# Casts of the attention's end moved to ScalarE, expert outputs scaled and stored by GpSimd, two passes and SyncE stores in the tail

## Chip, cores and metric

The kernel runs on one core of one Trainium2 chip. The metric is the device time of one launch in microseconds (us), lower is better. In the text PE is TensorE, DVE is VectorE, ACT is ScalarE, POOL is GpSimd and SP is SyncE.

## What is computed

One layer of a hybrid backbone, 512 latent tokens behind 256 context tokens, D = 1024, all in fp32. Three mixers (pooling, a two-way mLSTM, a two-way state-space scan) read one input projection; their branches are gated, summed and projected. Then comes a mixture of 32 experts (top 1 of 4 groups, top 2 of 8 in it), and a final RMSNorm:

```python
def mlstm_out(h, o, norm_g):
    hn = h * lax.rsqrt(jnp.mean(h * h, axis=-1, keepdims=True) + EPS)
    hn = hn.reshape(b, l, D_MLSTM) * norm_g.astype(F32)
    return (jax.nn.sigmoid(o.astype(F32)) * hn).astype(o.dtype)
...
    def expert_block(args):
        xblk, e = args
        a = jax.nn.silu(xblk @ w_gate[e]) * (xblk @ w_up[e])
        return a @ w_down[e]
    yb = lax.map(expert_block, (xb, block_expert)).reshape(cap, d)
    y = jax.ops.segment_sum(yb * buf_w[:, None].astype(yb.dtype), buf_tok, ...)
...
    xl = xl + mod_l[5] * hier_moe(hl, *moe_w)
    return rmsnorm(xl, g_final)
```

`mod_l[5]` is a row of 1024 numbers, the same for all tokens.

## The kernel before, in words

The program is written out by hand for five engines; each has its own list of instructions, run in order, and they meet at semaphores. Large products are done in three fp32r passes: a matrix is split in a rounded high part and the rest. VectorE makes the high parts (`high_weights`, L1560, 128x1024 of a weight chunk; `high_operand`, L1564, 128x512 of an operand), GpSimd subtracts them from the whole to get the low parts (`low_weights`, L563, and `low_operand`, L570), and `tile_w3` (L881) multiplies high by high, high by low and low by high. A tile of `tile_w3` waits for `w_lo` of its weight unit, and the projection `o` as a whole for `op_lo` at 8, the eight low parts of the hidden state. Weight chunks of 2 MB come over SyncE's queue into two ring slots.

**Attention** (the mLSTM). Per head h, `score` on TensorE (L944) makes six banks of scores, ScalarE copies them (L1372) and makes the decays by exponentials (`exps`, L1383 to L1389) from `mrow`, a row of maxima that GpSimd broadcasts over the partitions by a DMA (L637), and from `diag`, two masked copies of it (L644). VectorE multiplies decays and scores (`weights`, L1739), TensorE weighs the values (`weigh`, L957) in three banks in turn, and VectorE divides and adds (`outputs`, L1748 to L1755), which frees the banks (`av_read`). VectorE's order is `weights(h, 0)`, `outputs(h - 1, 1)`, `weights(h, 1)`, `outputs(h, 0)`; for the last head, eight `high_operand` and four `high_weights("o")` stand ahead of `outputs(3, 0)`. GpSimd does the low parts of both only behind all its broadcasts and masks.

**Experts.** All tokens of an expert are gathered into blocks of 64 by one-hot matmuls (L1198); a table in memory says how many blocks each expert has, and each engine runs a dynamic loop over experts and blocks. In a block: gate and up projections (L1220), ScalarE copies half of the gate product (`gate_low`, L1523), VectorE adds the halves (L2097), ScalarE applies Silu (L1526), VectorE multiplies by up (L2100), TensorE transposes (L1227), VectorE copies (`aT`, L2104), and TensorE projects down (L1237). The result lies in two halves of partitions: ScalarE copies one (`y_low`, L1532), VectorE adds the other (`y_sb`, L2109, `y_ok2`), and ScalarE's queue stores the block to `y_scr` (L1534). Before it overwrites `y_low` ScalarE waits for the store of the block before (`y_out`). `match_rows` (L2064) and `fill_onehot` (L2071) on VectorE prepare the one-hot matrix of a block two ahead. Expert weights, 6 MB each, come over SyncE's queue into six slots of 2 MB (two experts); a slot is loaded again when its product is done (L549).

**Tail.** When all stores are in, ScalarE signals `blocks_done` (L1537); GpSimd broadcasts the modulation row `mod_out` and `g_final` (L758, L759) and gathers the two expert rows of each token with eight indirect DMAs (L762). VectorE makes four passes a tile (L2124 to L2127: first weight, second weight, modulation, residual), ScalarE squares and takes the root (L1540, L1541), VectorE scales (L2117), and GpSimd's queue stores the four tiles (L767).

## Time and profile before

| | us |
|---|---|
| median of 3 runs (lowest, highest) | 1759.5 (1753.38, 1759.99) |
| the profiled execution's own time | 1758.86 |
| its span in the trace | 1757.0 |
| TensorE busy | 1565.6 (89%) |
| VectorE busy | 861.4 (49%) |
| GpSimd busy | 482.2 (27%) |
| ScalarE busy | 415.2 (24%) |
| attention (first score to first `o` matmul) | about 269 to 403 |
| expert loop | about 1228 to 1712 |

The span runs from the first to the last instruction of the trace, and the sum in the prediction is made against this one execution. Busy times of the engines overlap; what counts is what an engine that sets the end waits for, so stretches and waits are read, not totals. In rows of the timeline the bracket at the end is the time in which the engine sat idle before the instruction, and what ended it. "xN" merges N instructions in a row.

### The profile page before, as it was taken

The numbers are of one execution on the slowest core, as the hardware profiler recorded it, in microseconds if no ns is written. First come the engines' busy times: TensorE is split into PE (matmuls) and PEld (weight loads), VectorE is DVE, ScalarE is ACT, GpSimd is POOL, SyncE is SP. The second block draws the span as 40 slices with busy tenths as digits, with TensorE's granted clock in tenths as the row PEclk, the third lists the DMA queues.
The fourth block names the chain that finished last, engine by engine and source line by source line (L and its number), as shares of the span: only waits on it lengthen the run. The fifth ranks groups of instructions, "written<-read, shape, count | busy, mean of one in ns | idle before, by whom it ended". The sixth has DMA issues, their size and how long they took to land.

```text
span 1757.0 us, 25046 instructions
## 1 busy us (share of the span) xinstructions
PE 1565.6 (89%) x9869; PEld 1042.1 (59%) x9870; DVE 861.4 (49%) x1274; ACT 415.2 (24%) x818; POOL 482.2 (27%) x322
## 2 busy tenths in 40 slices
PE   4999998959999898888699999893999999999990
PEld 2688544748788785555578858762444444444440
DVE  2898402663436684447945863517333333333335
ACT  2432104322001123631200110025222222222221
POOL 2333201153643223333664554716000000000002
PEclk8899999979999998889889999996999999999995
DMA  9212512001221213319112412604999999999964
GB/s 324 92 48 96 144 48 84 12 1 48 96 96 48 97 49 144 135 59 333 48 48 96 168 50 97 240 29 116 377 429 428 429 429 428 429 429 429 429 253 173
DMA packets 66941, 329.95 MB, mean 188 GB/s; under 512 B 3868, under 2 KB 4236, under 8 KB 53824
## 3 DMA queue, kind: packets, MB, share of 16 engines
q1 hardware_dynamic: 58320, 292.56, 42.2%
q0 software_dynamic: 5504, 27.76, 4.6%
q10 hardware_dynamic: 3056, 8.79, 1.3%
q8 instruction: 41, 0.67, 0.2%
q14 instruction: 20, 0.16, 0.0%
HBM read 311.98 MB, written 17.13 MB: 187 GB/s over the span
## 4 chain that ended last, share of the span: by engine, by line
PE 75%; DVE 9%; DMA 9%; ACT 3%; issue 2%; POOL 1%; SPq 1%; ACTq 0%; DVEq 0%; POOLq 0%
PE bank L881 36%; PE bank L1220 9%; DMA arena<-in_w_exp_up_dram 6%; PE bank L1237 5%; PE bank L925 5%; PE bank L1198 4%; PE bank L957 3%; PE bank L1029 3%; PE bank L944 2%; DMA arena<-in_w_ada_dram 2%; PE bank L1227 1%; ACT arena L1434 1%; PE bank L1051 1%; PE bank L791 1%; PE bank L1132 1%
## 5 line engine op out<-in xcount | busy, mean ns | idle before, releaser
L563 POOL TENSOR_TENSOR ring_low<-arena,w_high 128x1024 fp32r<-128x1024 f32 x104 | 263.4, 2536 | 329.2 <-DVE w_high L1560 329.1
L1220 PE MATMUL bank<-arena 128*64 128x512 f32 x1056 | 234.0, 593 | 7.8 <-DMA arena<-in_w_exp_up_dram 6.3
L881 PE MATMUL bank<-hT_low,w_high 128*128 128x512 f32 x576 | 227.1, 394 | 0.0
L1560 DVE CAST w_high<-arena 128x1024 fp32r<-128x1024 f32 x104 | 95.7, 927 | 189.7 <-PE bank L881 138.7
L1220 PEld LDWEIGHTS bank<-arena 128*64 128x64 f32 x1056 | 75.1, 137 | 160.6 <-issue 146.6
L881 PE MATMUL bank<-h_high,w_high 128*128 128x512 f32 x384 | 152.0, 396 | 0.6 <-DVE arena L1785 0.6
L881 PE MATMUL bank<-h_high,ring_low 128*128 128x512 f32 x384 | 150.2, 391 | 0.0
L758 POOL DMA_DIRECT2D arena<-mod_scr x1 | 0.6, 566 | 498.9 <-ACT ms L1537 498.9
L1673 DVE SCALAR_TENSOR_TENSOR arena<-arena,vec 128x512 f32<-128x512 f32 (+1 forms) x156 | 133.5, 856 | 5.5
L1198 PEld LDWEIGHTS bank<-arena 128*128 128x128 bf16 x3264 | 103.3, 99 | 41.6 <-issue 41.6
L881 PEld LDWEIGHTS bank<-hT_low,w_high 128*128 128x128 f32 x576 | 110.1, 191 | 22.4 <-issue 0.2
L1198 PE MATMUL bank<-arena 128*128 128x64 bf16 x3264 | 107.8, 194 | 14.6 <-DVE arena L2071 14.6
L1237 PE MATMUL bank<-arena 128*64 128x512 f32 x528 | 120.6, 598 | 0.0
L2109 DVE TENSOR_TENSOR arena<-bank,arena 64x512 f32<-64x512 f32 x66 | 42.3, 678 | 121.6 <-ACT arena L1532 121.6
L957 PE MATMUL bank<-arena 128*128 128x257 f32 x288 | 69.2, 403 | 23.8 <-DVE arena L1753 19.2
L1313 ACT ACTIVATE arena<-bank 128x512 f32<-128x512 f32 (+1 forms) x52 | 35.7, 692 | 211.3 <-PE bank L881 211.3
L925 PE MATMUL bank<-arena 128*128 128x512 f32 x192 | 82.8, 593 | 0.0
L881 PEld LDWEIGHTS bank<-h_high,ring_low 128*128 128x128 f32 x384 | 72.6, 189 | 15.5
L881 PEld LDWEIGHTS bank<-h_high,w_high 128*128 128x128 f32 x384 | 72.7, 189 | 15.3 <-issue 0.8
L957 PEld LDWEIGHTS bank<-arena 128*128 128x128 f32 x288 | 58.1, 203 | 36.1 <-DVE arena L1753 20.4
L881 PE MATMUL bank<-br_high,w_high 128*128 128x512 f32 x192 | 74.7, 389 | 0.0
L881 PE MATMUL bank<-br_high,ring_low 128*128 128x512 f32 x192 | 74.7, 389 | 0.0
(405 smaller groups left out, 2625.4 us busy)
## 6 DMA issues: line engine op xcount, KB each, us to landing
arena<-in_w_exp_gate_dram SPq DMA_DIRECT2D x32, 2048.0 KB, 17.2
arena<-in_w_exp_up_dram SPq DMA_DIRECT2D x32, 2048.0 KB, 19.9
arena<-in_w_exp_down_dram SPq DMA_DIRECT2D x32, 2048.0 KB, 18.3
arena<-in_w_in_dram SPq DMA_DIRECT2D x22, 2048.0 KB, 7.7
arena<-in_w_ada_dram SPq DMA_DIRECT2D x12, 2048.0 KB, 9.4
arena<-in_w_branch_dram SPq DMA_DIRECT2D x6, 2048.0 KB, 8.0
y_scr<-arena ACTq DMA_DIRECT2D x33, 256.0 KB, 7.8
arena<-a_scr POOLq DMA_DIRECT2D x4, 2048.0 KB, 9.3
```

Of the source, the lines that this page charges most:

```text
L563: g.tensor_tensor(raw_tile(u, ring_low), raw_tile(u), w_high[u % NHI].bitcast(f32), ALU.subtract).then_inc(w_lo, 1)
L881: ins = mm(bk(gi)[:, 0:n_tok], a[:, k, :], b, start=k + j == 0, stop=(k, j) == (KT - 1, 2))
L925: ins = mm(bk(gi)[:, :], tok, ring[n % NW][:, k, :], start=k == 0, stop=k == KT - 1)
L957: ins = mm(bank[(4, 6, 7)[n % 3]][:, 0:HD + 1], attn[u % 2][:, cc, P * i:P * i + P], vone[:, cc, (HD + 1) * h:(HD + 1) * (h + 1)], start=j ...
L1029: ins = mm(bk(gi)[:, :], hT[:, k, P * i:P * i + P], ring[n % NW][:, k, :], start=k == 0, stop=k == KT - 1)
L1198: ins = mm(bank[(0, 5)[half]][:, BS * (m % 4):BS * (m % 4) + BS], part[:, i, P * m:P * m + P], onehot[:, i, :], start=i + j == 0, stop=(i, ...
L1220: ins = mm(bank[1 + j][at:at + BS, :], xg[:, k, :], w[:, k, :], start=k < 2, stop=k >= KT - 2)
L1237: ins = mm(bank[3 + half][BS * odd:BS * odd + BS, :], aT[:, f + odd, :], w[:, f + odd, 512 * half:512 * half + 512], start=f == 0, stop=f ...
L1313: A(o, i_, ACT.Copy).then_inc(act_read, 1)
L1560: v.tensor_copy(w_high[u % NHI], raw_tile(u)).then_inc(w_hi, 1)
L1673: ins = v.scalar_tensor_tensor(a, src[:, j:j + w], tap(j), a, ALU.mult, ALU.add)
L2109: v.tensor_tensor(y_sb[0:BS, 512 * half:512 * half + 512], bank[3 + half][0:BS, :], y_low[0:BS, 512 * half:512 * half + 512], ALU.add).the ...
```

## The change

- VectorE no longer casts the hidden state (`h_high1`) at the end of attention: ScalarE does, behind its last exponentials. The first four `o` weight casts stand ahead of attention on VectorE, and their low parts ahead of the broadcasts on GpSimd.
- In the expert loop GpSimd multiplies each block of y by the modulation row and stores it. `y_scaled` orders multiplication, a small mark and the store; `y_gone`, raised by a second mark behind the store, is what ScalarE now waits for before `y_low`. The broadcasts of the modulation row and `g_final` are issued ahead of the loop, and `match_rows` stands behind the copy of `aT`.
- In the tail two passes a tile are left (first weight with residual, second weight), the gathers are issued by GpSimd straight after its loop, and SyncE stores the output.

Line numbers are those of each kernel's own file; the hunk with the semaphores' names is left out.

```diff
@@ -351,6 +351,7 @@
         y_sb = area(39456, D)
+        y_mark = area(34900, 2)
         w_route = area(33280, KT, WIDE)
@@ -548,6 +549,10 @@
                                      ).then_inc(expert_in[s], 16)
+            for i in range(NC_LAT):
+                sp.wait_ge(fin_ok, i + 1)
+                sp.dma_start(out[0][P * i:P * i + P, :], yg[2 * i]).then_inc(out_done, 16)
+            sp.wait_ge(out_done, 16 * NC_LAT)
@@ -629,6 +634,7 @@
             pool.wait_ge(m_out, 16)
+            low_weights("o", 0, 4)
             pool.wait_ge(gemm_done, place[("v", 11)] + 1)
@@ -644,7 +650,7 @@
             low_operand(0, hT, hT_low, h_high1)
-            low_weights("o", 0, 8)
+            low_weights("o", 4, 8)
             low_weights("mg1", 0, 4)
@@ -752,20 +758,26 @@
             pool.wait_ge(mod_out_s, 16)
-
-            pool.wait_ge(blocks_done, 1)
-            pool.wait_ge(idx_ok, 1)
+            pool.wait_ge(split_ok, 8)
             pool.dma_start(mod_out, mod_scr.partition_broadcast(P)).then_inc(mod_in_s, 16)
             pool.dma_start(g_last, g_final.partition_broadcast(P)).then_inc(mod_in_s, 16)
+            pool.wait_ge(idx_ok, 1)
+            pool.wait_ge(mod_in_s, 32)
+            pool.wait_ge(table_ok, 1)
+            n_blocks = pool.value_load(table[0:1, NE:NE + 1], min_val=NE, max_val=MAXB)
+            with pool.Fori(0, n_blocks, 1) as blk:
+                pool.wait_ge(y_ok2, blk * 2 + 4)
+                g.tensor_tensor(y_sb[0:BS, :], y_sb[0:BS, :], mod_out[0:BS, :], ALU.mult).then_inc(y_scaled, 1)
+                pool.wait_ge(y_scaled, blk * 2 + 1)
+                g.tensor_tensor(y_mark[0:BS, 0:1], mod_out[0:BS, 0:1], mod_out[0:BS, 0:1], ALU.mult).then_inc(y_scaled, 1)
+                pool.dma_start(y_scr[blk], y_sb[0:BS, :]).then_inc(y_out, 16)
+                pool.wait_ge(y_out, blk * 16 + 16)
+                g.tensor_tensor(y_mark[0:BS, 1:2], mod_out[0:BS, 0:1], mod_out[0:BS, 0:1], ALU.mult).then_inc(y_gone, 1)
             for i in range(NC_LAT):
...
                                          bounds_check=MAXB * BS - 1).then_inc(yg_in[i], 16)
-            for i in range(NC_LAT):
-                pool.wait_ge(fin_ok, i + 1)
-                pool.dma_start(out[0][P * i:P * i + P, :], yg[2 * i]).then_inc(out_done, 16)
-            pool.wait_ge(out_done, 16 * NC_LAT)
@@ -1396,6 +1408,10 @@
                 exps(h, 1)
+
+            act.wait_ge(gemm_done, place[("S", 6 * HEADS - 1)] + 1)
+            for m in range(KT):
+                A(h_high1[:, m, :], hT[:, m, :], ACT.Copy).then_inc(op_hi, 1)
@@ -1513,7 +1529,7 @@
                 take_gathered(0, half)
-            A(ms[:, 4:8], ms[:, 4:8], ACT.Silu).then_inc(y_out, 16)
+            A(ms[:, 4:8], ms[:, 4:8], ACT.Silu).then_inc(y_gone, 1)
             with act.Fori(0, NE // 2, 1) as ep:
@@ -1527,14 +1543,9 @@
                         act.wait_ge(y_mm, blk + 1)
-                        act.wait_ge(y_out, blk * 16 + 16)
+                        act.wait_ge(y_gone, blk + 1)
                         for half in range(2):
                             A(y_low[0:BS, 512 * half:512 * half + 512], bank[3 + half][BS:2 * BS, :], ACT.Copy).then_inc(y_lo, 1)
-                        act.wait_ge(y_ok2, blk * 2 + 4)
-                        act.dma_start(y_scr[blk], y_sb[0:BS, :]).then_inc(y_out, 16)
-            n_blocks = act.value_load(table[0:1, NE:NE + 1], min_val=NE, max_val=MAXB)
-            act.wait_ge(y_out, n_blocks * 16 + 16)
-            A(ms[:, 0:4], ms[:, 0:4], ACT.Copy).then_inc(blocks_done, 1)
             for i in range(NC_LAT):
@@ -1755,18 +1766,14 @@
+            for m in range(4):
+                high_weights("o", m)
             dve.wait_ge(em_ok, 1)
...
                 weights(h, 1)
-                if h == HEADS - 1:
-                    dve.wait_ge(gemm_done, place[("S", 6 * HEADS - 1)] + 1)
-                    for m in range(KT):
-                        high_operand(h_high1, hT, m)
-                    for m in range(4):
-                        high_weights("o", m)
                 outputs(h, 0)
@@ -2090,9 +2097,6 @@
                     with dve.Fori(first, end, 1) as blk:
-                        dve.wait_ge(row_ok, blk + 2)
-                        dve.wait_ge(hot_ok, blk + 2)
-                        match_rows(blk + 2)
                         dve.wait_ge(gate_lo, blk + 1)
@@ -2102,6 +2106,9 @@
                         v.tensor_copy(aT.rearrange("p f s -> p (f s)"), bank[6][:, 0:DE // P * BS]).then_inc(aT_ok, 1)
+                        dve.wait_ge(row_ok, blk + 2)
+                        dve.wait_ge(hot_ok, blk + 2)
+                        match_rows(blk + 2)
                         dve.wait_ge(gather_mm, blk * 2 + 4)
@@ -2117,14 +2124,11 @@
-            dve.wait_ge(mod_in_s, 32)
             for i in range(NC_LAT):
...
                 a, b = yg[2 * i], yg[2 * i + 1]
-                link(v.tensor_scalar(a, a, wtok[0][:, i:i + 1], None, ALU.mult))
-                link(v.scalar_tensor_tensor(a, b, wtok[1][:, i:i + 1], a, ALU.mult, ALU.add))
-                link(v.tensor_tensor(a, a, mod_out, ALU.mult))
-                v.tensor_tensor(a, a, xltok[:, i, :], ALU.add).then_inc(fin_ok_pre, 1)
+                link(v.scalar_tensor_tensor(a, a, wtok[0][:, i:i + 1], xltok[:, i, :], ALU.mult, ALU.add))
+                v.scalar_tensor_tensor(a, b, wtok[1][:, i:i + 1], a, ALU.mult, ALU.add).then_inc(fin_ok_pre, 1)
                 if i:
```

GpSimd where attention begins, before (`m_scr` is the row of maxima in memory, `mrow` and the masks lie in `arena`):

```order
L630 DMA m_scr<-arena 8x1x512
L637 DMA arena<-m_scr 128x1024
L644 TENSOR_TENSOR arena<-arena,hide_past 128x512
L644 TENSOR_TENSOR arena<-arena,hide_next 128x512
L637 DMA arena<-m_scr 128x1024
```

and in the changed kernel:

```order
L635 DMA m_scr<-arena 8x1x512
L568 TENSOR_TENSOR ring_low<-arena,w_high 128x8x128 x4
L643 DMA arena<-m_scr 128x1024
L650 TENSOR_TENSOR arena<-arena,hide_past 128x512
L650 TENSOR_TENSOR arena<-arena,hide_next 128x512
L643 DMA arena<-m_scr 128x1024
```

The four subtractions of `o` weights now stand between the store of the maxima and their first broadcast.

VectorE at the last head, from the last product of `weights(3, 1)` to the first tile of `outputs(3, 0)`, before:

```order
L1739 TENSOR_TENSOR arena<-arena 128x512
L1564 CAST h_high<-arena 128x512 x8
L1560 CAST w_high<-arena 128x1024 x4
L1748 TENSOR_SCALAR den<-bank,em 128x1
L1750 TENSOR_TENSOR den<-den,bank 128x1
L1751 RECIPROCAL den<-den 128x1
L1753 TENSOR_SCALAR arena<-bank,den 128x256
```

and in the changed kernel:

```order
L1750 TENSOR_TENSOR arena<-arena 128x384
L1750 TENSOR_TENSOR arena<-arena 128x512
L1759 TENSOR_SCALAR den<-bank,em 128x1
L1761 TENSOR_TENSOR den<-den,bank 128x1
L1762 RECIPROCAL den<-den 128x1
L1764 TENSOR_SCALAR arena<-bank,den 128x256
```

The casts of the hidden state and of the weights are gone from between the last product and `den`.

GpSimd at the end of the program, from the last split of the tokens, before:

```order
L752 TENSOR_TENSOR arena<-arena 128x8x64 x6
L758 DMA arena<-mod_scr 128x1024
L759 DMA arena<-in_g_final_dram 128x1024
L762 DMA arena<-y_scr,idx 128x1024 x8
L767 DMA out_dram<-arena 128x1024 x4
```

and in the changed kernel, from the head of its new loop (the two broadcasts, L762 and L763, stand ahead of it):

```order
L768 ISA
L770 TENSOR_TENSOR arena<-arena 64x1024
L771 REGISTER_ALU
L772 TENSOR_TENSOR arena<-arena 64x1
L773 ISA
L773 DMA y_scr<-arena 64x1024
L774 ISA
L775 TENSOR_TENSOR arena<-arena 64x1
L768 REGISTER_ALU
L768 COMPARE_AND_BRANCH
L778 DMA arena<-y_scr,idx 128x1024 x8
```

The multiplication (L770), its mark, the store and the second mark are run once a block, and the stores of the output are gone from this engine.

## Rows read from the trace of the kernel before

**Rows 1.** The page's chain of work that ended last, shares by engine
```profile
PE 75%; DVE 9%; DMA 9%; ACT 3%; issue 2%; POOL 1%; SPq 1%; ACTq 0%; DVEq 0%; POOLq 0%
```

**Rows 2.** Timeline, end of attention: start, length, engine, line, operation, idle before
```profile
370.70 9.16 DVE L1564 CAST h_high<-arena 128x512 fp32r<-128x512 f32 x8
371.20 11.45 POOL L570 TENSOR_TENSOR hT_low<-arena,h_high 128x512 fp32r<-128x512 f32 x8 [25.89 <-DVE h_high L1564]
379.79 8.90 DVE L1560 CAST w_high<-arena 128x1024 fp32r<-128x1024 f32 x4
382.61 10.58 POOL L563 TENSOR_TENSOR ring_low<-arena,w_high 128x1024 fp32r<-128x1024 f32 x4
...
389.77 13.40 PE L957 MATMUL bank<-arena 128*128 128x257 f32 x48 [18.33 <-DVE arena L1753]
```

**Rows 3.** Windows: us, busy by engine, TensorE's granted clock, DMA share, GB/s
```profile
1300.00:1400.00 100.00, 99.88 (x1062) 49.90 (x1060) 33.24 (x63) 25.87 (x49) 0.00 (x0) 1.00 1.01 429
1450.00:1573.00 123.00, 116.71 (x1224) 56.48 (x1221) 37.98 (x72) 30.22 (x57) 0.00 (x0) 1.00 1.01 429
389.80:396.00 6.20, 6.20 (x16) 5.02 (x17) 2.35 (x12) 0.00 (x0) 3.39 (x2) 0.55 0.00 0
```

**Rows 4.** Chain of waits, single pieces: start us, us, what
```profile
358.44 7.81 PE bank L957 x36
...
1712.33 2.92 DMA y_scr<-arena
...
1745.81 1.16 ACT arena L1540 x2
```

**Rows 5.** Timeline of ScalarE and VectorE in one block of the expert loop
```profile
1372.02 1.08 ACT L1532 ACTIVATE arena<-bank 64x512 f32<-64x512 f32 x2 [3.29 <-PE bank L1237]
...
1372.65 1.28 DVE L2109 TENSOR_TENSOR arena<-bank,arena 64x512 f32<-64x512 f32 x2 [3.68 <-ACT arena L1532]
...
1386.47 1.08 ACT L1532 ACTIVATE arena<-bank 64x512 f32<-64x512 f32 x2 [3.29 <-PE bank L1237]
```

**Rows 6.** Timeline of the tail
```profile
1717.42 1.11 POOL L762 DMA_INDIRECT arena<-y_scr,idx  x1 [0.30 <-issue]
...
1724.77 0.86 DVE L2124 TENSOR_SCALAR arena<-arena 128x1024 f32<-128x1024 f32 x1 [12.61 <-DMA arena<-y_scr,idx]
...
1747.51 1.28 DVE L2117 SCALAR_TENSOR_TENSOR arena<-arena,ms 128x1024 f32<-128x1024 f32 x1
```

**Rows 7.** Timeline, start of attention
```profile
268.99 0.57 POOL L637 DMA_DIRECT2D arena<-m_scr  x1 [53.69 <-PE bank L925]
...
271.40 0.36 DVE L1729 TENSOR_TENSOR ssd_small<-ssd_small 128x192 f32<-128x192 f32 x1 [44.13 <-ACT ssd_small L1364]
...
276.06 1.25 POOL L644 TENSOR_TENSOR arena<-arena,hide_past 128x512 f32<-128x512 f32 x1 [6.49 <-DMA arena<-m_scr]
...
280.22 1.32 ACT L1383 ACTIVATE arena<-arena,bkey 128x512 f32<-128x512 f32 x2
...
284.33 10.62 PE L957 MATMUL bank<-arena 128*128 128x257 f32 x36 [4.64 <-DVE arena L1739]
```

**Rows 8.** Durations (ns min/median/max) of VectorE's weight casts and POOL's subtractions
```profile
L1560 DVE CAST w_high<-arena x104: 679/694/2949, 49.6 to 1150.8; 128x1024 fp32r<-128x1024 f32 x104
...
L563 POOL TENSOR_TENSOR ring_low<-arena,w_high x104: 2342/2398/4374, 58.5 to 1151.5; 128x1024 fp32r<-128x1024 f32 x104
```

**Rows 9.** DMA issues: out<-in, queue, count, KB each, median us to landing
```profile
y_scr<-arena ACTq DMA_DIRECT2D x33, 256.0 KB, 7.8
...
y_scr<-arena POOLq DMA_DIRECT2D x16, 256.0 KB, 9.0
...
arena<-m_scr POOLq DMA_DIRECT2D x4, 512.0 KB, 4.0
...
out_dram<-arena POOLq DMA_DIRECT2D x4, 512.0 KB, 2.9
```

**Rows 10.** DMA queue of POOL in 200:216: packets, MB, share of 16 engines
```profile
q0 software_dynamic: 898, 2.85, 82.9%
```

More of the change, by code:

```diff
@@ L408, in build @@
         eq_ok, row_ok = sem("eq_ok"), sem("row_ok")
-        ada2_read, split_ok, split_hi, blocks_done = (
-            sem("ada2_read"), sem("split_ok"), sem("split_hi"), sem("blocks_done"))
+        ada2_read, split_ok, split_hi = (
+            sem("ada2_read"), sem("split_ok"), sem("split_hi"))
         xg_ok, gate_mm, up_mm, y_mm, gate_lo, up_lo, y_lo = (
@@ L415, in build @@
             sem("aT_ok"), sem("y_ok2"), sem("y_out"))
-        fin_ok_pre = sem("fin_ok_pre")
+        fin_ok_pre, y_scaled, y_gone = sem("fin_ok_pre"), sem("y_scaled"), sem("y_gone")
         mod_out_s, mod_in_s, yg_in, fin_ok = (
```

## The prediction

> **What bounds the kernel now.** I read the chain of waits first. TensorE holds 75% of it [rows 1], so an edit on another engine counts only where TensorE, or the end of the program, waits for it. There are three such places.
>
> First, the end of attention. VectorE finishes the weighting of the last head at 370.7, and then runs eight casts of the hidden state and four casts of `o` weights, up to 388.7. Only then does it take up `outputs(3, 0)`, which frees the banks that TensorE wants: TensorE sits idle 18.33 us [rows 2]. The idle stretch also costs clock: from 389.8 to 396.0 the granted clock is 0.55, the lower level (1.2 GHz), so its 48 matmuls take 13.40 us. At the full clock 36 of the same kind take 7.81 us, 0.217 each, so 48 would take 10.4 [rows 2 to 4].
>
> Second, the expert loop, 33 blocks for 32 experts. From 1300 to 1400 TensorE is busy 99.88 of 100 us while the DMA share is 1.01 at 429 GB/s; from 1450 to 1573 TensorE has 6 us of holes and the DMA is still at 1.01 [rows 3]. An expert is 6.29 MB of weights and one 0.26 MB store: 6.55 MB at 429 GB/s is 15.3 us. The blocks go by at 14.45 us from one evacuation of y to the next (1372.02 to 1386.47) [rows 5] while loads still run ahead, at 15.3 when they don't. So both are near their limits, and nothing here may get longer.
>
> Third, the tail. From the last store of y (issued 1712.33) nothing overlaps: store, gathers, four tiles of VectorE work, last store [rows 4, 6].
>
> **The end of attention.** The twelve casts leave this place. The first output of head 3 then ends, as it does now, 1.1 us after VectorE turns to it (388.7 to 389.77 [rows 2]): 370.8 + 1.1 = 371.9, and TensorE needs 10.4 us more with a clock that did not fall: 382.3. It must also find `op_lo` at 8. ScalarE is done with its exponentials by 370.7, since VectorE's last product waits for them; its 128x512 pieces take at most 0.66 us each (1.32 for two [rows 7]), so it feeds POOL faster than POOL subtracts. POOL needs 11.45 us for its eight beside VectorE's casts [rows 2], or 1.25 each alone, by the mask of the same size [rows 7]: from 371.3 this ends between 381.3 and 382.8. So the first `o` matmul starts at about 382.5, not at 389.77 + 13.40 = 403.2 less the overlap of a matmul's start, 402.8: **-20.3 us**, with ends -17.6 (the clock falls all the same) and -21.
>
> **What is moved ahead of attention.** The four `o` weight casts now stand on VectorE behind the coefficient product at 271.40, and POOL's four subtractions stand ahead of its first broadcast of `mrow`. That broadcast is what the first exponentials wait for. Now it is issued at 268.99 and usable at 276.06; its mask takes 1.25; the exponentials start at 280.22, when ScalarE has copied the scores, so there are 2.9 us to spare, and TensorE starts its first weighting 4.6 us after its scores, at 284.33 [rows 7]. In the changed kernel the first cast ends at 271.8 + 0.7 = 272.5, and POOL then takes 4 x 2.65 = 10.6 us (10.58 for four beside VectorE casts [rows 2]; 2.40 each alone, 4.37 at worst [rows 8]): 283.1. The broadcast lands 4.0 us after issue when no weight load runs beside it (7.0 where one does) [rows 7, 9]: 287.1. Mask: 288.4. The exponentials start 8.2 us late, and TensorE, which waits for them, with them: **+8.2 us**, ends +7 and +18 (four worst subtractions and a landing of 7). I take the middle since the 10.58 is the same four operations against the same casts. VectorE itself has nothing to do there until the exponentials come. TensorE's clock may fall a little longer after a gap of 13 us than after one of 4.6; I charge nothing and let the range hold it. The second broadcast is issued behind the second mask as now, some 10 us later than now, and the work that wants it is 8 us later too.
>
> The row shows VectorE's casts of weights at 2.2 us each beside POOL (8.90 for four) against a median of 0.69 [rows 2, 8]. The Trainium skill, "SBUF — State Buffer", section "Who interferes with whom", says of such a pair that the one issued second fully blocks until the first is done; by this rule the casts would stretch and the subtractions would not, and the front would cost 1.0 us less, with 2.40 a piece. The trace shows both stretched.
>
> **The expert loop.** Per block POOL multiplies y by the modulation row, marks, issues the store and marks its end. I put it at **0 us**, because this hides beside TensorE: y is summed at 1373.93, and the next evacuation, which now waits for `y_gone`, starts at 1386.47, 12.5 us later [rows 5]. The multiplication is bounded by POOL's fp32 operation on 1024 elements, 2.34 at least and 2.65 beside VectorE, say 2.4 [rows 2, 8]; two marks and four hand-overs 0.7; the store 7.8 as from ScalarE's queue, or 9.0, the median of 16 from POOL's queue at once [rows 9]. That is 10.9 to 12.1 of 12.5. If the cover goes, each microsecond over it is paid at most 33 times. The `match_rows` that goes behind `aT` is 0.8 us and must only be ready when the second gather ends; before the gate sum it had waited for nobody. The two broadcasts leave the tail for a stretch before the loop with an idle DMA.
>
> **The tail.** Start: the sum is ready at 1712.2. Before, store landed 2.92 us after issue, one ScalarE copy, two POOL broadcasts, first gather 1717.42, VectorE from 1724.77 [rows 4, 6]. After: 2.4 multiplication and 0.4 marks, store 2.9 (POOL's 512 KB store to `out` takes 2.9 [rows 9]), mark and loop exit 0.7: first gather at 1718.6, 1.2 late. But 1 MB of broadcasts no longer lies in front of the gathers (2.4 us at 429 GB/s): VectorE starts at 1723.6, say 1723.9 for a set-up that does not overlap. Work: of the four passes a tile two are left, at 1.28 each like the last pass [rows 6]; with the norm's reciprocal and its own pass a tile is 4.1 us. Laid out in order with ScalarE's square and root between (1.7 us from the start of a square, 1745.81, to the product, 1747.51 [rows 4, 6]), first passes end at 1726.5, 1729.1, 1733.6, 1737.7, and the last product at 1740.9, against 1748.8: -7.9. SyncE's store lands perhaps 0.4 later than POOL's (ScalarE's 256 KB took the 2.92 that POOL's 512 KB takes). **-7.5 us**, ends -10 and -4.
>
> The Trainium skill, "DMA: Bandwidth & Descriptors", section "SWDGE vs HWDGE vs iDMA", says that a store issued by GpSimd has descriptors computed in software and is slower to set up than one from ScalarE or SyncE; by its figures (about 1 us and 0.6 us to the first byte) the last y store would cost 0.4 us more and the last output 0.4 less than in my sum, in all nothing.
>
> **Sum**, against the profiled execution's own 1758.86 (span 1757.0): 1758.9 - 20.3 + 8.2 + 0 - 7.5 = 1739.3. The median of the three runs is 0.6 above it; I say **1739.5 us**, -1.1%. A measurement here tells about 0.5% (8.8 us) from no change.
>
> **Rivals.**
> (a) *The chain of y becomes the loop's bound; slower.* Evacuation and sum 1.9 (1372.02 to 1373.93), marks and hand-overs 0.7, multiplication 2.4, store L, back to evacuation: 5.0 + L. Place: ScalarE's wait for `y_gone`. It decides where 5.0 + L passes a block: at L = 9.4 where a block is 14.45, at 10.3 where it is 15.3. With L = 12, POOL's stores being set up late under a saturated DMA, a block takes 17.0 instead of 14.7 (24 of 14.45, 9 of 15.3): 33 x 2.3 = +76, **1815 us**. For it: the 9.0 of the zeroing stores. Against: those 16 queued behind each other. 0.12.
> (b) *A store from POOL takes more of the DMA.* From 200 to 216 POOL's zeroing stores moved 2.85 MB at 82.9% of 16 engines [rows 10]: 13.3 us, 1.22 per 0.26 MB; at the loop's 429 GB/s it is 0.61. If 0.61 more is charged for the 24 blocks that lie before 1573 (the last nine are TensorE's): +15, **1754 us**. Against: the 512 KB stores to `out` land in 2.9 [rows 9], which leaves no room for 2.4 of transfer; having 64 partitions as source and nothing beside may be the reason. 0.10.
> (c) *The front takes back what the end gives.* Subtractions of 4.4 and a landing of 7: +18 instead of +8, **1749 us**; 0.10.
> (d) *The casts are not off the path*: ScalarE or POOL is late, `op_lo` comes at 388: +5.5, **1745 us**; 0.06.
>
> **How the numbers follow.** The forecast has 0.62. Its own terms span 1732 to 1748; (b) to (d) end by 1756 in nearly all, (a) is left out: 1732 to 1756. Faster by over 0.5% (below 1750.7): the forecast, (d), most of (c): 0.75. Within: (b), rest of (c): 0.13. Slower: (a): 0.12.
>
> **What would show it.** TensorE's 18.33 us gap near 371 gone, and its granted clock whole after it; a gap of some 13 us instead of 4.6 before the first weighting, ended by the exponentials; blocks still 14.4 apart, with ScalarE's y evacuation released by TensorE and not by POOL; from last y sum to last product 29 us instead of 37. The prediction is wrong if ScalarE waits for `y_gone`, or if the front gap passes 20 us.

## The result, and the profile after

The changed kernel takes 1730.7 us, the median of 4 runs (1726.2 to 1732.8), against 1756.4 (1753.3 to 1760.0, 4 runs) for the kernel before on the same chip: ratio 0.985, 95% interval 0.982 to 0.988. It is 25.7 us faster, where 19.6 were forecast (1758.9 to 1739.3), and the time lies 1.3 us below the low end of the range. The sign, the attention part and the absence of a new bound in the loop were as forecast. The end of the program was not, and the loop and the tail each missed by about 2 us.

In the profiled execution the span is 1724.5 us. Timeline of the changed kernel, start of attention (start, length, engine, line, operation, count, idle before):

```profile
269.27 6.80 DVE L1571 CAST w_high<-arena 128x1024 fp32r<-128x1024 f32 x4
270.11 10.46 POOL L568 TENSOR_TENSOR ring_low<-arena,w_high 128x1024 fp32r<-128x1024 f32 x4 [57.25 <-DVE w_high L1571]
280.51 0.58 POOL L643 DMA_DIRECT2D arena<-m_scr  x1
284.50 1.25 POOL L650 TENSOR_TENSOR arena<-arena,hide_past 128x512 f32<-128x512 f32 x1 [3.41 <-DMA arena<-m_scr]
285.84 1.33 ACT L1395 ACTIVATE arena<-arena,bkey 128x512 f32<-128x512 f32 x2 [7.93 <-POOL arena L650]
...
289.96 10.10 PE L969 MATMUL bank<-arena 128*128 128x257 f32 x36 [12.68 <-DVE arena L1750]
```

These answer to [rows 7]. POOL's four subtractions take 10.46 us and stand ahead of the broadcast, the exponentials wait 7.93 for the mask behind it, and TensorE's gap before its first weighting is 12.68 us instead of 4.64: 8.0 more, as forecast. The end of attention, which answers to [rows 2]:

```profile
375.10 4.25 ACT L1414 ACTIVATE h_high<-arena 128x512 fp32r<-128x512 f32 x8
375.79 9.87 POOL L575 TENSOR_TENSOR hT_low<-arena,h_high 128x512 fp32r<-128x512 f32 x8 [25.35 <-ACT h_high L1414]
377.01 10.67 PE L969 MATMUL bank<-arena 128*128 128x257 f32 x48 [0.44 <-DVE arena L1764]
387.33 0.58 PE L893 MATMUL bank<-h_high,w_high 128*128 128x512 f32 x1
```

The idle 18.33 us are 0.44, and the same 48 matmuls take 10.67 instead of 13.40. ScalarE's eight casts take 0.53 us each, POOL ends its subtractions at 385.66, 1.7 us before TensorE comes to `o` at 387.33.

One block of the expert loop, which answers to [rows 5]:

```profile
1352.08 1.28 DVE L2116 TENSOR_TENSOR arena<-bank,arena 64x512 f32<-64x512 f32 x2 [3.60 <-ACT arena L1548]
1353.44 2.36 POOL L770 TENSOR_TENSOR arena<-arena 64x1024 f32<-64x1024 f32 x1 [3.33 <-DVE arena L2116]
...
1356.47 0.58 POOL L773 DMA_DIRECT2D y_scr<-arena  x1 [0.40 <-issue]
...
1364.39 0.18 POOL L775 TENSOR_TENSOR arena<-arena 64x1 f32<-64x1 f32 x1 [7.35 <-DMA y_scr<-arena]
...
1365.73 1.08 ACT L1548 ACTIVATE arena<-bank 64x512 f32<-64x512 f32 x2 [3.21 <-PE bank L1249]
```

POOL's mark is done at 1364.57, 1.16 us before ScalarE takes up y, and ScalarE is released by TensorE (L1249) and not by POOL; only in the first block, at 1237.71, it waited for POOL, 3.68 us. The blocks are 14.28 us apart (1352.08 to 1366.36). Before, they were 14.28 and 14.45 or so in turn.

The tail, which answers to [rows 6]:

```profile
1689.79 1.28 DVE L2116 TENSOR_TENSOR arena<-bank,arena 64x512 f32<-64x512 f32 x2 [3.60 <-ACT arena L1548]
1691.15 2.33 POOL L770 TENSOR_TENSOR arena<-arena 64x1024 f32<-64x1024 f32 x1 [8.07 <-DVE arena L2116]
...
1694.14 0.57 POOL L773 DMA_DIRECT2D y_scr<-arena  x1 [0.40 <-issue]
...
1698.11 1.12 POOL L778 DMA_INDIRECT arena<-y_scr,idx  x1 [0.80 <-issue]
...
1704.87 1.28 DVE L2130 SCALAR_TENSOR_TENSOR arena<-arena 128x1024 f32<-128x1024 f32 x1 [13.80 <-DMA arena<-y_scr,idx]
...
1712.05 9.78 SPq L554 DMA_DIRECT2D out_dram<-arena  x4
...
1720.19 1.28 DVE L2124 SCALAR_TENSOR_TENSOR arena<-arena,ms 128x1024 f32<-128x1024 f32 x1
```

From the end of the last y sum (1691.07) to the last product (1721.47) it is 30.4 us; before it was 36.6 (1712.16 to 1748.79). From the last product to the end of the span it is 3.0 us (1724.5); before it was 8.2 (1757.0). That second difference is in no term of the forecast.

Where the 32.5 us between the two spans went, by the ends of these stretches: first score matmul 2.4 earlier; from there to the first `o` matmul 13.1 less (133.7 to 120.6); to the start of the loop 3.7 less; loop to the last y sum 1.9 less; to the last product 6.2 less; to the end 5.2 less. The first and the third have no edit in them, and the experiments below tell what they are.

### The profile page after: what moved, and what is told of

Same layout as the page of the kernel before. It is cut to its first block, busy times and chain, and to the rows that moved or that the text cites. A ratio compares the mean times of both kernels' runs of the same rounds, so it can differ in the third digit from the quotient of the medians.

```text
span 1724.5 us, 25268 instructions
## 1 busy us (share of the span) xinstructions
PE 1550.6 (90%) x9869; PEld 1033.5 (60%) x9870; DVE 839.8 (49%) x1258; ACT 419.0 (24%) x825; POOL 587.2 (34%) x450
## 3 DMA queue, kind: packets, MB, share of 16 engines
q0 software_dynamic: 7568, 34.32, 5.8%
## 4 chain that ended last, share of the span: by engine, by line
PE 51%; issue 24%; DVE 9%; POOL 8%; DMA 4%; ACT 3%; SPq 1%; POOLq 0%; DVEq 0%; ACTq 0%
PE bank L893 34%; PE bank L937 5%; POOL arena L770 5%; PE bank L969 3%; PE bank L1041 3%; DMA arena<-in_w_ada_dram 2%; PE bank L956 2%; DVE arena L1961 1%; ACT arena L1450 1%; POOL y_scr L773 1%; DMA arena<-in_w_in_dram 1%; PE bank L1063 1%; SPq L520 1%; DVE arena L1906 1%; DVE w_high L1571 1%
## 5 line engine op out<-in xcount | busy, mean ns | idle before, releaser
L770 POOL TENSOR_TENSOR arena<-arena 64x1024 f32<-64x1024 f32 x33 | 77.7, 2356 | 136.6 <-DVE arena L2116 136.6
L1249 PE MATMUL bank<-arena 128*64 128x512 f32 x528 | 120.6, 598 | 0.0
L775 POOL TENSOR_TENSOR arena<-arena 64x1 f32<-64x1 f32 x33 | 6.1, 186 | 236.3 <-DMA y_scr<-arena 236.3
L2104 DVE TENSOR_TENSOR arena<-bank,arena 128x512 f32<-128x512 f32 x33 | 35.3, 1071 | 82.6 <-PE bank L1232 82.6
```

The source lines that it names most:

```text
L770: g.tensor_tensor(y_sb[0:BS, :], y_sb[0:BS, :], mod_out[0:BS, :], ALU.mult).then_inc(y_scaled, 1)
L1249: ins = mm(bank[3 + half][BS * odd:BS * odd + BS, :], aT[:, f + odd, :], w[:, f + odd, 512 * half:512 * half + 512], start=f == 0, stop=f ...
```

## The experiments

Each was timed beside the kernel before on the same chip; the medians of before lie between 1754.5 and 1757.2, and differences of 2 or 3 us between medians taken on different chips say little. The theory was that the time comes from four places: attention, the pace of the blocks, the work of the tail, and the close of the program.

**e1, outputs stored from POOL's queue again.** The changed kernel, with this taken from SyncE's queue and put behind the gathers on POOL's:

```diff
-            for i in range(NC_LAT):
-                sp.wait_ge(fin_ok, i + 1)
-                sp.dma_start(out[0][P * i:P * i + P, :], yg[2 * i]).then_inc(out_done, 16)
-            sp.wait_ge(out_done, 16 * NC_LAT)
...
+            for i in range(NC_LAT):
+                pool.wait_ge(fin_ok, i + 1)
+                pool.dma_start(out[0][P * i:P * i + P, :], yg[2 * i]).then_inc(out_done, 16)
+            pool.wait_ge(out_done, 16 * NC_LAT)
```

> The changed kernel with one part undone: the four output stores go back to GpSimd's queue. From the last product (last L2124) to the end of the span the kernel before took 8.2 us and the changed one 3.0. Theory: the queue makes this difference, because a program whose last wait stands on GpSimd ends some 5 us after its last store has landed. Then the last product to the end is 8 us again, and the kernel is 5 us slower than the changed one (about 1736 where that is 1731). Rival: the stores have nothing to do with it and the profiled run of the change was merely a fast one. Then it stays at 3 us and the time is that of the change, within 1 us.

Measured 1738.1 us (ratio 0.989, 0.987 to 0.992), 7.4 over the changed kernel. The timeline of its end, and its span:

```profile
1727.29 1.28 DVE L2124 SCALAR_TENSOR_TENSOR arena<-arena,ms 128x1024 f32<-128x1024 f32 x1
1728.87 0.53 POOL L779 DMA_DIRECT2D out_dram<-arena  x1 [1.10 <-DVE arena L2124]
```

```profile
core 0: 1739.5 us, clock 0.946
```

The last product ends at 1728.57, and the end is 10.9 us behind it, 7.9 more than with SyncE's stores, and 2.7 more than in the kernel before, so the price is larger than the 5 us expected. The store's queue is worth 5 to 8 us at the end, although the stores themselves land in 2.9 us (POOL's) and 2.6 us (SyncE's) from issue.

**e2, the subtractions behind the last mask.** The changed kernel, with

```diff
             pool.wait_ge(m_out, 16)
-            low_weights("o", 0, 4)
...
+            low_weights("o", 0, 4)
             low_operand(0, hT, hT_low, h_high1)
```

> The changed kernel, with GpSimd's four subtractions for the o weights moved from ahead of the first broadcast to behind the last mask of attention, where it is idle. VectorE's casts stay ahead. Theory: the 12.7 us gap of TensorE before the first weighting is the wait for that broadcast, and goes back to 4.6 us; the o projection still finds all its low parts. Then 8 us faster than the changed kernel (about 1723 where that is 1731). Rival: the subtractions are then late for the o projection or slow VectorE's products, and half or more of the 8 us comes back at the end of attention.

Measured 1722.7 us (ratio 0.981, 0.978 to 0.983), 8.0 under the changed kernel, and the fastest version here. TensorE's timeline, first weighting:

```profile
281.14 11.05 PE L969 MATMUL bank<-arena 128*128 128x257 f32 x36 [4.64 <-DVE arena L1750]
```

and POOL's, behind its last mask:

```profile
340.79 1.77 POOL L649 TENSOR_TENSOR arena<-arena,hide_next 128x512 f32<-128x512 f32 x1 [5.99 <-ACT arena L1401]
342.52 9.26 POOL L568 TENSOR_TENSOR ring_low<-arena,w_high 128x1024 fp32r<-128x1024 f32 x4
367.91 4.96 POOL L575 TENSOR_TENSOR hT_low<-arena,h_high 128x512 fp32r<-128x512 f32 x4 [16.13 <-ACT h_high L1414]
```

The gap is back at 4.64, 8.0 less, as expected. Not all of it is gain: the 36 matmuls behind the gap take 11.05 us where they took 10.10 in the changed kernel. The granted clock in their first 6 us is 0.50 here (the lower level, 1.2 GHz) and 0.66 there. From the first score to the first `o` matmul it is 113.5 us against 120.6, so the earlier place of the subtractions cost 7.1 us net. The subtractions lie in a hole of POOL that ends at 367.9; the earlier place bought nothing.

**e3, `match_rows` at the head of the block again.** The changed kernel, with

```diff
+                        dve.wait_ge(row_ok, blk + 2)
+                        dve.wait_ge(hot_ok, blk + 2)
+                        match_rows(blk + 2)
                         dve.wait_ge(gate_lo, blk + 1)
```

and the same three lines taken from behind `aT`.

> The changed kernel with match_rows back at the head of the block on VectorE. Blocks paced by TensorE are 14.28 us apart in the changed kernel, 14.28 to 14.47 before. Theory: ScalarE's queue, which no longer issues the store, made this, so the blocks stay 14.28 apart and the time is that of the changed kernel within 1 us. Rival: the place of match_rows made it; then half of the blocks are 14.45 apart again and the loop is 2 to 3 us longer. A second rival: two SBUF inputs on VectorE beside GpSimd's multiplication make both longer, 2.36 us becomes about 3, still hidden.

Measured 1733.8 us (1725.4 to 1734.7), ratio 0.986 (0.983 to 0.989), the same as the changed kernel by both intervals. Its 32 intervals between y sums add up to 466.0 us against 466.2, most of them 14.28: the move is worth nothing that can be seen here, and it does not make the pace.

**e4, POOL's part of a block made longer.** The changed kernel, with

```diff
+        spare = area(35000, D)
...
                 g.tensor_tensor(y_sb[0:BS, :], y_sb[0:BS, :], mod_out[0:BS, :], ALU.mult).then_inc(y_scaled, 1)
+                g.tensor_tensor(spare[0:BS, :], g_last[0:BS, :], mod_out[0:BS, :], ALU.mult)
```

> The changed kernel with a second GpSimd multiplication of 64x1024 in each block (into a spare tile, nothing reads it), between the first one and the mark. In the changed kernel the second mark of the store ends 1.2 us before ScalarE's next evacuation of y, and evacuation to evacuation by way of the store takes 13.3 us of 14.28. Theory of the hidden chain: with 2.36 us more it is 15.6 us, longer than a block of either kind (14.28 paced by TensorE, 15.3 by the DMA), so ScalarE waits for y_gone, every block takes 15.6, and the loop grows from 483 to 515: 32 us slower than the changed kernel. Rival: the chain has more room than it seems, because one block's delay is caught up in the DMA-paced stretch; then under 12 us slower.

Measured 1743.7 us (ratio 0.992, 0.990 to 0.995), 13.0 over the changed kernel: far from the theory's 32, and 1 us above the rival's 12. The timeline of one block:

```profile
1362.55 2.37 POOL L771 TENSOR_TENSOR arena<-arena 64x1024 f32<-64x1024 f32 x1 [2.08 <-DVE arena L2118]
...
1364.90 2.35 POOL L772 TENSOR_TENSOR arena<-arena 64x1024 f32<-64x1024 f32 x1
```

and the waits of ScalarE from 1240 to 1700 (in total, times, longest):

```profile
ACT arena L1550 <- POOL arena L777: 179.5, 30, 6.5
...
ACT arena L1550 <- PE bank L1251: 3.2, 1, 3.2
```

Here the chain of y does bound the loop: ScalarE waits for POOL's mark in 30 of 31 blocks. The first 14 intervals have a mean of 15.18 us; rival (a)'s formula gives 5.0 + 2.35 + 8.0 (this run's landing) = 15.35. So the formula holds in this stretch, and 2.35 us more on POOL was enough to pass the slack of 1.2. The price is 13 and not 33 times 0.9 us; the likely reason is that the weight loads get ahead while TensorE runs slower. In the changed kernel nine later intervals are 15.28 long, at the DMA's pace; in e4 the same nine have a mean of 14.96. Of some 12 us lost in the first fourteen, 3 come back there, and 4 are lost again in the last nine.

**e5, SyncE's output stores alone.** The kernel before, with the output stores and their wait moved from POOL to SyncE as in the change.

> The kernel before, with one edit: the four stores to `out` and the wait for them are on SyncE's queue instead of POOL's. Theory (POOL's queue at the end of the program costs by itself): from VectorE's last product to the end of the span 3.0 us as in the changed kernel instead of 8.2, so about 5 us faster than the kernel before, 1752 us. Rival (the 5 us are of the fused passes or of the order of the tail): 8 us from last product to end stay, and the time is the same within 1 us.

Measured 1749.9 us against 1755.3 (11 and 21 runs), ratio 0.997 (0.996 to 0.999): 5.5 us. The last product ends at 1741.57 and the span at 1744.6, 3.0 behind it, while from last sum to last product it is 36.3 as before. The edit costs no work and saves 5.2 us at one place.

**e6, the attention part alone.** The kernel before, with the casts on ScalarE, the four `o` casts and the four subtractions moved as in the change.

> The kernel before with the attention part of the change alone (casts of the hidden state on ScalarE, o-weight casts and POOL's four subtractions moved ahead); loop and tail as before. Theory (the parts add up): the first o matmul 13 us earlier counted from the first score matmul, blocks 14.28 and 14.45 in turn and 8.2 us at the end as before: 13 us faster than the kernel before, 1744 us. Rival (part of what the traces show upstream, 2.4 us before the first score and 3.0 between the o product and the loop, belongs to the change as well): 16 to 18 us faster, 1740 us.

Measured 1739.7 us (1739.2 to 1745.0, 5 runs), ratio 0.992 (0.990 to 0.994): 15.7 less in the median, 10 to 17 by the interval, so both expectations stand in it. The traces decide. From the first score matmul (266.91) to the first of `o` (387.51) it is 120.6 us here, 13.1 less than in the kernel before and the same as in the changed kernel; loop and end are as before (468.0 and 8.2). In the stretches without an edit the first score matmul starts between 265.5 and 270.0 us in the fourteen traces of this study, whatever the kernel, and the stage from the first matmul of L1029 (L1041 in the changed kernel, 671.9 there) to the first of the loop takes 536.1 to 537.8 us in eleven of them and 540.1 to 541.6 in three (the kernel before, e1 and e3); e5 and e8, with the attention of before, took 537.4 and 536.8. The profiled execution of the kernel before had a late start and 540.1. The 2.4 and most of the 3.7 us above are this spread, and no part of the change; what makes it is open.

**e7, outputs stored from ScalarE's queue.** The changed kernel, with ScalarE issuing each store behind the next tile's root and waiting for all four, nothing on SyncE.

> The changed kernel with the four stores to `out` issued and awaited by ScalarE instead of SyncE. Theory (POOL is the exception): end 3 us after the last product, time as the changed kernel within 1 us, 1731 us. Rival (SyncE's queue, which has been moving 2 MB loads, is the exception and any other queue ends late): 8 to 11 us from last product to end, 1737 us.

Measured 1729.8 us, and 3.1 us from the last product (1725.20) to the end (1728.3). POOL is the exception, not SyncE.

**e8, y stored from POOL's queue, and nothing else.** The kernel before, with

```diff
+            with pool.Fori(0, n_blocks, 1) as blk:
+                pool.wait_ge(y_ok2, blk * 2 + 4)
+                g.tensor_tensor(y_mark[0:BS, 0:1], ones[0:BS, 0:1], ones[0:BS, 0:1], ALU.mult).then_inc(y_seen, 1)
+                pool.dma_start(y_scr[blk], y_sb[0:BS, :]).then_inc(y_out, 16)
+                pool.wait_ge(y_out, blk * 16 + 16)
+                g.tensor_tensor(y_mark[0:BS, 1:2], ones[0:BS, 0:1], ones[0:BS, 0:1], ALU.mult).then_inc(y_gone, 1)
...
-                        act.wait_ge(y_out, blk * 16 + 16)
+                        act.wait_ge(y_gone, blk + 1)
...
-                        act.wait_ge(y_ok2, blk * 2 + 4)
-                        act.dma_start(y_scr[blk], y_sb[0:BS, :]).then_inc(y_out, 16)
```

> The kernel before, with ScalarE's per-block store of y and its wait replaced by a POOL mark, POOL's store and a second mark (y_gone); no multiplication by the modulation row in the loop, attention, match_rows and tail passes as before, the two 512 KB broadcasts still behind the last store. Theory (the store's issue and its wait on ScalarE's queue made gate_low late in every other block): blocks 14.28 apart instead of 14.28 and 14.45 in turn, loop 1.5 to 2 us shorter, the rest unchanged: 2 us faster, 1755 us. Rival (the moved match_rows or DMA made the difference): blocks 14.28 and 14.45 in turn, same time or 1 us slower for POOL's later store at the end.

Measured 1756.3 us against 1755.3, ratio 1.0005 (0.999 to 1.002): the same time, which was the rival's, but by other steps. The blocks are 14.28 apart throughout, as the theory said, and the loop is 1.5 us shorter from sum to sum (466.5 against 468.0). What takes this back is the end: from the last product (1742.72) to the end (1753.7) it is 11.0 us instead of 8.2, for the reason that e12 shows. What slowed the blocks before is seen in ScalarE's waits from 1240 to 1440 in the kernel before:

```profile
ACT arena L1523 <- issue: 27.4, 8, 3.6
...
ACT arena L1523 <- PE bank L1220: 18.2, 6, 3.1
```

and in the changed kernel:

```profile
ACT arena L1539 <- PE bank L1232: 32.5, 14, 2.4
```

and in e8 itself:

```profile
ACT arena L1530 <- PE bank L1227: 33.0, 14, 2.4
```

L1523 (L1539 in the changed kernel, L1530 in e8) evacuates the low half of the gate. In half of the blocks before, it had nothing left to wait for and still came late, behind the wait for the sum, the store's issue and the loop's own turn on ScalarE's queue; in the other two it waits for TensorE alone in all 14. e8 takes the wait and the issue away together, so which of them made the delay is not shown.

**e9, POOL issues, SyncE waits.** e1, with `wait_ge(out_done, ...)` moved from POOL's queue to SyncE's.

> The changed kernel with the four stores to `out` issued by POOL as in e1, but the wait for their completion on SyncE's queue, so that POOL's last instruction is the issue of the last store. Theory A (POOL needs some 8 us from its last instruction to the close of the program, whatever is waited for): the end comes some 8 us after the last issue instead of the 10.6 of e1, since the landing of 2.9 now lies beside it; 1736 us. Theory B (the cost is POOL's wait for its own stores): 3 us from issue to end, 1731 us. Theory C (the cost belongs to the landing of stores that POOL has issued): 10.6 as in e1, 1738 us.

**e10, POOL last, without a store.** The changed kernel, with this behind the gathers on POOL:

```diff
+            pool.wait_ge(fin_ok, NC_LAT)
+            g.tensor_tensor(end_mark[0:BS, 0:1], mod_out[0:BS, 0:1], mod_out[0:BS, 0:1], ALU.mult).then_inc(y_scaled, 1)
```

> The changed kernel, outputs stored from SyncE's queue as there, with one 64x1 multiplication more on POOL that waits for the last product of the tail (nothing is stored from POOL at the end). Theory A (POOL's close of some 5 to 8 us is hidden in the changed kernel only because POOL ends 13 us before the rest): from the last product to the end 8 us instead of 3.0, 1736 us. Theory B (only a store from POOL's queue costs at the end): 3.0 us, 1731 us.

**e12, more packets on POOL's queue.** e1, with the sixteen zero stores to the spare rows made a second time at about 214 us.

> e1 (stores to `out` on POOL's queue) with the 16 zero stores to spare rows of y_scr made twice, the second time at about 214 us, where POOL waits for nothing else to do until 268. From the last issue on POOL to the end of the span e1 took 10.63 us with 8144 packets on q0 and the kernel before 7.91 with 5504: 2.7 us for 2640 packets more. Theory (the close of POOL's queue costs by what it has carried in the whole program): 1280 packets more, so 1.3 us more, 11.9 us. Rival (it costs by what is in POOL's program, its loop, and not by packets): 10.6 as in e1.

Measured: e9 1733.3, e10 1734.8 us (before 1754.5), e12 1737.8 (one run). The medians lie between the theories' times, so the traces have to decide. The last rows of POOL and the spans, e9:

```profile
1720.76 0.53 POOL L780 DMA_DIRECT2D out_dram<-arena  x1 [1.09 <-DVE arena L2124]
```

```profile
core 0: 1728.9 us, clock 0.950
```

e10:

```profile
1721.33 0.18 POOL L783 TENSOR_TENSOR arena<-arena 64x1 f32<-64x1 f32 x1 [13.28 <-DVE arena L2127]
```

```profile
core 0: 1728.8 us, clock 0.950
```

and e12, with its queue (packets, MB, share):

```profile
1724.11 0.53 POOL L782 DMA_DIRECT2D out_dram<-arena  x1 [1.10 <-DVE arena L2127]
```

```profile
core 0: 1736.1 us, clock 0.947
q0 software_dynamic: 9424, 40.61, 7.1%
```

In e9 nothing on POOL waits for a landing, and the end is still 7.6 us behind its last issue (1721.29). In e10 a 64x1 multiplication stands last on POOL, SyncE stores as in the change, and the end is 7.3 us behind it. So it takes neither a store at the end nor a wait for one; the wait only adds the landing (10.63 us from the last issue to the end in e1, 8.1 in e9).

What POOL does in that time is a row of the trace. It does not stand in the timeline, since it is of the sequencer (the part of an engine that waits, branches and issues), but among the instructions of L175, `with es:`, the block that the whole program stands in. POOL's last long instruction there is a DRAIN (count, duration in ns, start in us), in the kernel before:

```profile
L175 POOLq DRAIN  x1: 4642/4642/4642, 1752.2 to 1752.2; - x1
```

in e1, e9, e10 and e12, in this order:

```profile
L175 POOLq DRAIN  x1: 7337/7337/7337, 1731.9 to 1731.9; - x1
L175 POOLq DRAIN  x1: 7898/7898/7898, 1720.7 to 1720.7; - x1
L175 POOLq DRAIN  x1: 7262/7262/7262, 1721.3 to 1721.3; - x1
L175 POOLq DRAIN  x1: 8643/8643/8643, 1727.2 to 1727.2; - x1
```

and in the changed kernel:

```profile
L175 POOLq DRAIN  x1: 15316/15316/15316, 1701.7 to 1701.7; - x1
```

In the kernel before and in e1, e9, e10 and e12 the other engines are released 0.2 us behind it, and the program ends. In the changed kernel it starts beside the gathers, whose last is issued at 1708.5, and is over at 1717.0, 7.5 us before the end: this is how the change hides it. VectorE's DRAIN takes 1.3 us, ScalarE's 0.3 and SyncE's 0.01.

e12 tells what it depends on. The next table has the DRAIN; in e9 and e10, where it begins before POOL's last instruction is done, it is counted from the end of that one (1721.29 and 1721.51).

| kernel | DMAs issued by POOL | packets on q0 | DRAIN, us | last store on POOL to the end, us |
|---|---|---|---|---|
| before, e6 | 56 | 5504 | 4.64, 4.64 | 7.91, 7.91 |
| e10 | 85 | 7568 | 7.03 | - |
| e9 | 89 | 8144 | 7.35 | 8.1 |
| e1, e8 | 89 | 8144 | 7.34, 7.34 | 10.63, 10.68 |
| e12 | 105 | 9424 | 8.64 | 11.99 |

The forecast for e12 (11.9 against 10.6) was made from packets, 2.7 us for 2640, and it came true. But every store that e1 or e12 adds has 80 packets, so these three cannot tell packets from stores. The other columns can: by DMAs the DRAIN is 82 to 83 ns each in all seven traces of the table. By packets the steps give 1.02 ns each, which makes 5.6 us for the kernel before instead of 4.64, and e10, four stores of 144 packets below e9, would be 0.6 us shorter where it is 0.3. So the number of DMAs is what fits. No run was made to part the two, and why a DRAIN should take longer for DMAs that landed long before is open. So is the changed kernel's own: it ends 8.5 us behind the last gather's issue, where 85 DMAs would make 7.0.

The Trainium skill, "Runtime: NRT & Kernel Launch", section "The ~15µs preamble/postamble breakdown", lists a closing barrier of about 1.5 us in which all engines wait for each other, and about 2 us for another barrier with the reset of the DMA rings. A wait of all for the last one agrees with the traces; fixed times of that size do not account for 4.6 to 8.6 us on POOL, nor for their growth.

**e11, e2 with the multiplication in two halves.**

```diff
-                pool.wait_ge(y_ok2, blk * 2 + 4)
-                g.tensor_tensor(y_sb[0:BS, :], y_sb[0:BS, :], mod_out[0:BS, :], ALU.mult).then_inc(y_scaled, 1)
-                pool.wait_ge(y_scaled, blk * 2 + 1)
+                for half in range(2):
+                    pool.wait_ge(y_ok2, blk * 2 + (half + 3))
+                    g.tensor_tensor(y_sb[0:BS, 512 * half:512 * half + 512], y_sb[0:BS, 512 * half:512 * half + 512],
+                                    mod_out[0:BS, 512 * half:512 * half + 512], ALU.mult).then_inc(y_scaled, 1)
+                pool.wait_ge(y_scaled, blk * 3 + 2)
```

> The changed kernel with the four subtractions of `o` weights behind the last mask of attention (e2), and POOL's multiplication of y in two halves of 512 columns, each when its half of the sum is there. Theory: attention as in e2; blocks stay 14.28 apart (POOL is not on the path); the last store is issued 1.1 us sooner after the last sum, the only place where it counts: 1.1 us under e2's 1722.7, 1721.6 us. Rival (two POOL instructions beside VectorE's sum stretch each other and the sum): blocks 14.4 and 1726 us.

Measured 1724.0 us (1718.6 to 1726.6), ratio 0.982 (0.979 to 0.984), no different from e2. The blocks stay at 14.28, so the rival falls; but the store is issued only 0.45 us sooner behind the sum (2.62 against 3.07), and one gather took 1.89 us to issue where the others take 1.0:

```profile
1696.79 1.89 POOL L780 DMA_INDIRECT arena<-y_scr,idx  x1 [0.30 <-issue]
...
1700.39 1.28 DVE L2132 SCALAR_TENSOR_TENSOR arena<-arena 128x1024 f32<-128x1024 f32 x1 [1.27 <-DMA arena<-y_scr,idx]
```

VectorE waited 1.27 us for its second tile, where it was 0.49 in e2, and from last sum to last product it is 30.4 us in both. The expected 1.1 was counted at the first tile, which came 0.8 sooner, and the path goes through the second.

## Why the prediction was right and where it was wrong

**What bounds the kernel** held: all of the gain lies at the end of attention, in the loop's pace and behind the last block.

**The front, +8.2.** Measured 8.0 (gap 12.68 against 4.64), by the steps named: subtractions 10.46 for the 10.6 forecast, landing 4.0. The longer gap did not cost clock, as I had thought possible; the 36 matmuls behind it took 10.10 us instead of 10.62. e2 took the gap back whole. POOL took 2.6 a piece and VectorE's casts 1.7, against 2.40 and 0.69 as medians before [rows 8]: both stretched, and the row of the kernel before was the better guide. Taken one by one, they stretch in turn:

```profile
270.11 2.66 POOL L568 TENSOR_TENSOR ring_low<-arena,w_high 128x1024 fp32r<-128x1024 f32 x1 [57.25 <-DVE w_high L1571]
270.47 2.84 DVE L1571 CAST w_high<-arena 128x1024 fp32r<-128x1024 f32 x1
...
272.73 2.79 POOL L568 TENSOR_TENSOR ring_low<-arena,w_high 128x1024 fp32r<-128x1024 f32 x1
...
278.23 2.34 POOL L568 TENSOR_TENSOR ring_low<-arena,w_high 128x1024 fp32r<-128x1024 f32 x1
```

The cast of 270.47 ends at 273.32, 0.55 us behind the subtraction that was running (272.76). The next subtraction starts at 272.73, while that cast still runs, and takes 0.45 us more than the last one, which has no cast beside it. This agrees with the rule cited from the Trainium skill, "SBUF — State Buffer", section "Who interferes with whom", that of two which want the shared pair of ports the one issued first has it and the other fully blocks. What was wrong is what I worked out from it, that the subtractions would not stretch and the front would cost 1.0 less: in a series each of the two is at times the second.

**The end of attention, -20.3.** Measured -21.1: first score to first `o` is 13.1 less with the front's 8.0 in it. The gap gives 17.9, the clock at the end 2.7 (13.40 to 10.67), and the rest, 0.5, is the faster first weighting named above. Rivals (c) and (d) did not come about.

**The loop, 0.** Measured -1.9. The bound side was right: the store from POOL lands in 7.9 us, 5.0 + 7.9 = 12.9 stays under 14.28, and the nine DMA-paced blocks are still 15.28, so rivals (a) and (b) fell. The miss is that I took 14.45 as the block and never asked why every other one was 14.28. The step said what POOL takes on and not what ScalarE's queue loses; e8, with that loss alone, has 1.5 us of it.

**The tail, -7.5.** Two terms stood in it, and both missed. To the last product I forecast -7.9 and it was -6.2. The passes came out as laid out (16.6 us from VectorE's first pass to the last product, 17.0 forecast), but VectorE starts 13.8 us behind the last sum where I had 11.7. I had credited 2.4 us for the broadcasts that no longer lie ahead of the gathers, while from first gather to first pass it went only from 7.35 to 6.76. The other 0.6 us lie ahead of the first gather (7.0 behind the sum, 6.4 forecast).

**The end of the program, +0.4.** This is the step that failed most: measured -5.2, and with the forecast's +0.4 in its place the time would have been about 1736, inside the range. I set SyncE's store against POOL's by their landing times and took the landing for the end of the program; even there the sign was wrong, as SyncE's store lands in 2.6 us and POOL's in 2.9. The rows were there: the last issue of the kernel before,

```profile
1749.09 0.53 POOL L767 DMA_DIRECT2D out_dram<-arena  x1 [1.10 <-DVE arena L2117]
```

its landing 2.9 later, and a span of 1757.0, which leaves 5 us that no store explains and of which POOL's DRAIN is 4.64. The Trainium skill, "DMA: Bandwidth & Descriptors", section "SWDGE vs HWDGE vs iDMA", says that a store of GpSimd is slower to set up, by my estimate from the page's figures 0.4 us, and the step took that for all the difference that the queue makes. e5, e7, e9 and e10 show that it is POOL's close, which the change takes off the path only because POOL ends early.

**The base and the range.** The sum was made against one execution of 1758.9, and later medians of the kernel before were 1754.5 to 1757.2. This gave away another 2 us. The range's low end of 1732 was also not worked out: the ends named with the terms add up to 1735 to 1755, not to 1732 to 1748. The time fell 1.3 us below 1732, so any one of the end, the loop's 1.9 and the base would have been enough to put it there; the end is by far the largest. Put together, -13.1 - 1.9 - 6.2 - 5.2 = -26.4 from 1756.4 is 1730.0, against 1730.7 measured.

## What to carry to other kernels

Subtract the landing of the last store from the end of the span before pricing a tail: what is left belongs to an engine's close, and here it was 5 to 9 us of POOL's DRAIN, gone from the path by letting SyncE or ScalarE issue the last stores and letting POOL end early. The timeline does not show it; look at each engine's last sequencer rows. When work moves from one queue to another, cost also what the old queue no longer issues or waits for. And look for the hole nearest to the use before moving a step forward: the subtractions paid 7 to 8 us for standing 70 us sooner than they had to.

## What was not expected of the hardware

POOL's closing DRAIN grows with the DMAs that POOL issued in the whole program, by 82 to 83 ns each at 56, 85, 89 and 105 of them; why is open. A block of the loop made 0.9 us longer costs less than that in the end, probably because the weight loads get ahead during it: e4 lost 13 us and not 30.
